# Token sums of squares on TensorE: one stationary block of 128 columns replaced by two blocks of 64

## The chip, the core and the metric

The kernel runs on one core of a Trainium2 chip. The metric is the device time of one execution in microseconds (us); three executions of the kernel before took 2959.12, 2959.41 and 2960.02 us.

## What is computed

The reference is two blocks of a transformer-like model on 512 tokens of 1024 features, all in float32. The first block has two layers, each a mixer (dilated attention, then a gated linear recurrence) and a gated feed-forward network; the second has two layers of three attention branches (compressed, selected and windowed; forgetting; memory) that are gated and merged. What matters here is that nearly every stage is normed:

```python
def rms_norm(x, g):
    xf = x.astype(jnp.float32)
    y = xf * lax.rsqrt(jnp.mean(xf * xf, axis=-1, keepdims=True) + RMS_EPS)
    return (y * g.astype(jnp.float32)).astype(x.dtype)

def _rmsnorm(x, g): ...            # the same, eps 1e-6; also per head of 64 or 128 for queries and keys
```

The mean runs over the features, and the kernel holds features on the partitions. So each mean needs a sum over partitions, for every token.

## The kernel before, in words

Activations lie feature-major: a tile has 128 features on the partitions and 512 tokens (256 for the memory) along the free axis, and eight such chunks hold the 1024 features. Every weight comes as a "unit" of 128 x 1024, 432 units in all, in the fixed order of `unit_order`. SyncE loads the units into three slots, GpSimd splits each into a high and a low float32r part (lines 2497 and 2501), and TensorE multiplies it (`pe_unit`, lines 421 to 423): for each of eight chunks high x high, high x low, low x high, each a matmul of 128 stationary columns and 512 (or 256) moving ones. A slot comes free when TensorE has used it.

Sums over the features are made on TensorE. ScalarE squares a chunk (or a head's tile), and the squares are the stationary operand, 128 tokens at a time; the moving operand is a column of ones, so the sum of each token lands on its own partition of one PSUM column. The operands are plain float32, and each such call shows in the trace as two weight loads and two matmuls. Three places do this:

- `pe_sum_tokens` (line 461), for the norms ahead of the layers and of the memory. In `pe_norm_start` the loop runs over chunks k: TensorE multiplies the first two weight units with chunk k (lines 448, 449, 453), then adds the squares of chunk k (four tiles of 128 tokens). It waits for ScalarE's high part (line 535), VectorE's low part (line 550) and the square (line 540). ScalarE has two squares in turn for the norms "ffn0", "lru" and "ffn1", and waits ahead of the square of chunk k for the sum of chunk k - 2. For the norms "attn" and the second block's layer 1, VectorE adds the squares of chunks 0 to 6 first, so that only two loops are left. The memory's norm has two tiles of 128 tokens and is spread over the projections (`pe_memory`), two chunks at a step.
- `pe_add_tokens` (line 527), for the norm behind each mixer and each feed-forward network of the first block (`pe_post_begin`): one loop over the sum of seven squares, three warming matmuls (line 507), one loop over the last square, ten more warming matmuls, and then the factor, found by VectorE (line 564 and on), is spread over the partitions.
- `pe_later`, branch "sums" (line 1537), for each query or key tile of the second block's projections. The moving operand is one column of ones for heads of 128, and two columns that select halves of the partitions for heads of 64. A loop of four tiles (two for memory keys) stands between two projections of 24 matmuls each.

`start` is given for the first tile's matmul, later ones add to or overwrite their own columns of the bank, and the last matmul of a loop signals `tokens_summed`, for which VectorE waits to find the factor (`dve_norm_factor`, `dve_post_begin`, and the groups of the projections).

A few other matmuls already use less than 128 rows or columns, none of them touched: line 1853 (31 stationary columns, a sum for the compressed keys, right behind a loop of line 1537), line 1858 (31 rows), line 1863 (64 columns) and line 1565 (32 rows).

Of the kernel before, what the change touches and what calls it, by code (L numbers as in the profile page):

```python
# [14 lines left out]
P = 128  # L15
# [440 lines left out]
        yield  # L456


def pe_sum_tokens(pe, c, bank, sq, n_tiles, first, last, key):
    for t in range(n_tiles):  # L460
        m = pe.matmul(bank[:, t:t + 1], sq[:, t * P:t * P + P], c.ones[:, 0:1], start=first and t == 0, stop=last, skip_group_check=True)  # L461
    c.s.tokens_summed.on(m, key)


# [6 lines left out]
def pe_norm_sum(pe, c, z, k):  # L471
    if z.added and k < DC - 1:
        return
    b = c.bank[z.banks[0]]
    if z.added:
        pe.wait_ge(*c.s.squares_added[z.name, DC - 2])
        pe_sum_tokens(pe, c, b, z.square(0), z.n_tiles, True, False, (z.name, 0))
    pe.wait_ge(*c.s.squared[z.name, k])
    pe_sum_tokens(pe, c, b, z.square(k), z.n_tiles, k == 0, k == DC - 1, (z.name, k))
# [30 lines left out]
def pe_post_begin(pe, c, name):  # L510

    b, sums = POST_BANKS[name == "attn_out"]
    pe.wait_ge(*c.s.squares_added[name, DC - 2])
    pe_add_tokens(pe, c, c.bank[sums], c.acc, True)
    pe_warm(pe, c, b, 3)
    pe.wait_ge(*c.s.squared[name, DC - 1])
    c.s.tokens_summed.on(pe_add_tokens(pe, c, c.bank[sums], c.sq[(DC - 1) % 2], False), ("post", name))
    pe_warm(pe, c, b, 10)
    pe.wait_ge(*c.s.bank_copied[name, DC - 1])
    pe.wait_ge(*c.s.factor_found["post", name])  # L520
    pe_spread(pe, c, c.bank[6], c.narrow, TT, ("post", name))
    pe_warm(pe, c, b, 10)


def pe_add_tokens(pe, c, bank, sq, first):
    for t in range(TT):
        m = pe.matmul(bank[:, t:t + 1], sq[:, t * P:t * P + P], c.ones[:, 0:1], start=first and t == 0, stop=not first, skip_group_check=True)
    return m


# [968 lines left out]
def pe_free(pe, c, b):  # L1499

    if c.free[b]:
        pe.wait_ge(*c.free[b])


def pe_projections(pe, c, layer):
    z, zm = c.layer_norm(layer), c.memory_norm(layer)
    every, groups = slots(c)
    compressed, memory = pe_compressed(pe, c, layer), pe_memory(pe, c, zm)
    c.free = {b: None for b in range(8)}
    pe_norm_start(pe, c, z, [("z", layer, m) for m in range(3)])  # L1510
    for m in range(SLOTS_TWO + 1):
        if m < SLOTS_TWO:
            s = every[m]
            if m >= 3:
                pe_free(pe, c, m % 4)
                if m == 11:
                    pe.wait_ge(*c.s.lo_done[zm.name, DC - 1])
                    pe.wait_ge(*c.s.wide_ready[zm.name])
                hi, lo = (zm.hi, zm.lo) if s.memory else (z.hi, z.lo)
                pe_project(pe, c, ("z", layer, m), c.bank[m % 4][:, 0:s.n], hi, lo)  # L1520
            c.free[m % 4] = c.s.squared["ep", layer, m] if s.kind in ("q", "k") else c.s.evicted["z", layer, m]
        for what, s in later(every, groups, m):
            pe_later(pe, c, layer, what, s)
        if m >= 4:
            next(compressed, None)
            next(memory, None)
            next(memory, None)


def pe_later(pe, c, layer, what, s):  # L1530
    if what == "sums":
        pe.wait_ge(*c.s.squared["ep", layer, s.m])
        pe_free(pe, c, 7)
        rhs = c.kk[:, K_HALF:K_HALF + 2] if s.heads == 2 else c.ones[:, 0:1]
        for t in range(s.tiles):
            col = s.group.col + s.at + t * s.heads
            m = pe.matmul(c.bank[7][:, col:col + s.heads], c.ep_sq[s.turn % 2][:, t * P:t * P + P], rhs, start=t == 0, stop=True, skip_group_check=True)  # L1537
        c.s.tokens_summed.on(m, ("ep", layer, s.m))
    elif what == "factors":
        c.free[7] = c.s.factor_found["ep", layer, s.last]  # L1540
    elif what == "spread":
        pe.wait_ge(*(c.s.widened[layer, s.m] if s.heads == 2 else c.s.factor_found["ep", layer, s.group.last]))
        pe_free(pe, c, 6)
        for t in range(s.tiles):
            r = c.ep_wide[s.m % 2][:, t * P:t * P + P] if s.heads == 2 else s.group.r[:, s.at + t:s.at + t + 1].to_broadcast([P, P])
            m = pe.matmul(c.bank[6][:, t * P:t * P + P], r, c.ident[:, :], is_transpose=True)
        c.s.factor_spread.on(m, ("ep", layer, s.m))
        c.free[6] = c.s.stored["ep", layer, s.m]
    elif what == "rope":
        pe.wait_ge(*(c.s.stored["ep", layer, s.m] if s.kind == "k" else c.s.bank_copied["z", layer, s.m] if s.kind == "q" else c.s.evicted["z", layer, s.m]))  # L1550
        pe_free(pe, c, 5)
        c.s.rotated.on(pe.matmul(c.bank[5][:, :], c.kk[:, K_ROT:K_ROT + P], s.dst, start=True, stop=True), (layer, s.m))
        c.free[5] = c.s.dve_step["rot", layer, s.m]
    elif what == "turn":
        pe.wait_ge(*c.s.evicted["z", layer, s.m])
        pe_free(pe, c, 4)
        for t in range(s.tiles):
            m = pe.matmul(c.bank[4][:, t * P:t * P + P], c.ep_vt[s.turn % 2][:, t * P:t * P + P], c.ident[:, :], is_transpose=True)
        c.s.rows_turned.on(m, (layer, s.m))
        c.free[4] = c.s.rows_out[layer, s.m]  # L1560
    elif what == "gates":
        pe.wait_ge(*c.s.act_step["gates", layer])
        pe_free(pe, c, 4)
        for t in range(TT):
            m = pe.matmul(c.bank[4][:, t * 32:t * 32 + 32], c.gs[0:32, t * P:t * P + P], c.ident[0:32, 0:32], is_transpose=True)
        c.s.rows_turned.on(m, (layer, s.m))
        c.free[4] = c.s.gate_rows[layer]
# [1176 lines left out]
```

## Time and profile before

| | |
|---|---|
| median of three executions | 2959.41 us |
| the profiled execution, its own time | 2957.38 us |
| its span, first to last instruction | 2955.9 us |
| TensorE matmuls, busy | 2913.9 us (99%), 15096 matmuls |
| TensorE weight loads, busy | 2451.5 us (83%) |
| GpSimd, busy | 1934.9 us (65%) |
| VectorE, busy | 1511.9 us (51%) |
| ScalarE, busy | 838.7 us (28%) |
| DMA | 85 GB/s on average |

How to read it: the profile comes from one execution; its own time lies 1.5 us above the span. PE are matmuls, PEld weight loads, which overlap matmuls. Durations of matmuls include the way through the array and are modelled, so the distance from one start to the next tells the rate. In the timeline, instructions of one line that overlap or adjoin are merged, with a count.

### The profile page before, as it was taken

The numbers are of one execution on the slowest core, as the hardware profiler recorded it, in microseconds if no ns is written. First come the engines' busy times: TensorE is split into PE (matmuls) and PEld (weight loads), VectorE is DVE, ScalarE is ACT, GpSimd is POOL, SyncE is SP. The second block draws the span as 40 slices with busy tenths as digits, with TensorE's granted clock in tenths as the row PEclk, the third lists the DMA queues.
The fourth block names the chain that finished last, engine by engine and source line by source line (L and its number), as shares of the span: only waits on it lengthen the run. The fifth ranks groups of instructions, "written<-read, shape, count | busy, mean of one in ns | idle before, by whom it ended". The sixth has DMA issues, their size and how long they took to land.

```text
span 2955.9 us, 41384 instructions
## 1 busy us (share of the span) xinstructions
PE 2913.9 (99%) x15096; PEld 2451.5 (83%) x15096; DVE 1511.9 (51%) x3195; ACT 838.7 (28%) x1963; POOL 1934.9 (65%) x2192
## 2 busy tenths in 40 slices
PE   9999999999999999999999999999999999999999
PEld 8888888888888878888888888888888888888887
DVE  3444345577711775777124736663234654673332
ACT  1221223322211533222012226562102214563110
POOL 6656554899977788999775861226778673213776
PEclk9999999999999999999999999999999999999999
DMA  4222221222222222222323320112233331111222
GB/s 147 82 90 82 88 86 59 79 100 93 100 96 90 79 86 75 97 100 99 107 86 129 107 86 30 37 37 72 100 114 114 104 100 61 37 36 44 93 94 92
DMA packets 71497, 251.99 MB, mean 85 GB/s; under 512 B 8576, under 2 KB 9600, under 8 KB 70528
## 3 DMA queue, kind: packets, MB, share of 16 engines
q1 hardware_dynamic: 66976, 234.91, 23.8%
q10 hardware_dynamic: 4320, 14.42, 1.3%
q8 instruction: 123, 2.02, 0.3%
q14 instruction: 78, 0.64, 0.1%
HBM read 239.87 MB, written 2.10 MB: 82 GB/s over the span
## 4 chain that ended last, share of the span: by engine, by line
PE 91%; DVE 4%; POOL 2%; issue 2%; ACT 1%; DMA 0%; DVEq 0%; ACTq 0%; SPq 0%; POOLq 0%
PE bank L421 24%; PE bank L423 24%; PE bank L422 24%; PE bank L2148 4%; PE bank L2133 2%; POOL w_lo L2501 1%; PE bank L461 1%; PE bank L448 1%; PE bank L453 1%; PE bank L1537 1%; PE bank L449 1%; PE bank L2114 1%; DVE at_st L2241 1%; POOL w_hi L2497 1%; PE bank L1833 0%
## 5 line engine op out<-in xcount | busy, mean ns | idle before, releaser
L2501 POOL TENSOR_TENSOR w_lo<-w_raw,w_hi 128x256 fp32r<-128x256 f32 x1728 | 1401.0, 841 | 36.1
L2497 POOL TENSOR_SCALAR w_hi<-w_raw 128x1024 fp32r<-128x1024 f32 x432 | 491.3, 1137 | 954.2 <-PE bank L423 859.7
L421 PE MATMUL bank<-in_hi,w_hi 128*128 128x512 f32 x1408 | 554.7, 394 | 0.7 <-POOL w_lo L2501 0.7
L423 PE MATMUL bank<-in_hi,w_lo 128*128 128x512 f32 x1408 | 548.9, 390 | 0.0
L422 PE MATMUL bank<-in_lo,w_hi 128*128 128x512 f32 x1408 | 548.4, 390 | 0.0
L421 PE MATMUL bank<-z_hi,w_hi 128*128 128x512 f32 x976 | 391.9, 402 | 0.0
L423 PE MATMUL bank<-z_hi,w_lo 128*128 128x512 f32 x976 | 381.0, 390 | 0.0
L422 PE MATMUL bank<-z_lo,w_hi 128*128 128x512 f32 x976 | 380.2, 390 | 0.0
L423 PEld LDWEIGHTS bank<-in_hi,w_lo 128*128 128x128 f32 x1408 | 264.3, 188 | 55.4
L421 PEld LDWEIGHTS bank<-in_hi,w_hi 128*128 128x128 f32 x1408 | 264.6, 188 | 53.8 <-issue 1.1
L422 PEld LDWEIGHTS bank<-in_lo,w_hi 128*128 128x128 f32 x1408 | 264.7, 188 | 52.7
L423 PEld LDWEIGHTS bank<-z_hi,w_lo 128*128 128x128 f32 x976 | 183.2, 188 | 39.2
L422 PEld LDWEIGHTS bank<-z_lo,w_hi 128*128 128x128 f32 x976 | 183.6, 188 | 38.7 <-issue 2.9
L421 PEld LDWEIGHTS bank<-z_hi,w_hi 128*128 128x128 f32 x976 | 183.5, 188 | 38.3 <-issue 2.9
L2241 DVE TENSOR_REDUCE at_st<-bank 128x1 f32<-128x256 f32 (+4 forms) x256 | 113.3, 442 | 144.2 <-PE bank L2116 70.7
L2161 ACT ACTIVATE at_pt<-bank 128x256 f32<-128x256 f32 (+3 forms) x256 | 104.3, 407 | 169.8 <-PE bank L2133 167.7
L421 PE MATMUL bank<-ffn_hidden_hi,w_hi 128*128 128x512 f32 x384 | 149.7, 390 | 0.0
L423 PE MATMUL bank<-ffn_hidden_hi,w_lo 128*128 128x512 f32 x384 | 149.5, 389 | 0.0
L422 PE MATMUL bank<-ffn_hidden_lo,w_hi 128*128 128x512 f32 x384 | 149.5, 389 | 0.0
L683 DVE TENSOR_TENSOR out_squares<-out_squares,square 128x512 f32<-128x512 f32 x28 | 28.7, 1024 | 230.7 <-ACT square L674 230.5
L1188 DVE TENSOR_TENSOR ffn_raw<-bank,factor_wide 128x512 f32<-128x512 f32 x96 | 65.4, 684 | 116.2 <-PE bank L423 107.7
L2403 DVE TENSOR_TENSOR merge_g<-bank,z_factor_wide 128x512 f32<-128x512 f32 x48 | 32.2, 686 | 140.5 <-PE bank L423 140.5
(459 smaller groups left out, 5136.9 us busy)
## 6 DMA issues: line engine op xcount, KB each, us to landing
w_raw<-in_units SPq DMA_DIRECT2D x434, 512.0 KB, 3.4
o_all<-in_cmp_w ACTq DMA_DIRECT2D x4, 1024.0 KB, 5.8
x_res<-in_x ACTq DMA_DIRECT2D x4, 512.0 KB, 7.9
bias<-in_bias ACTq DMA_DIRECT2D x8, 256.0 KB, 2.6
mem_in<-in_mem ACTq DMA_DIRECT2D x2, 1024.0 KB, 7.8
nsa_q_hi<-nsa_q_hi SPq DMA_DIRECT2D x16, 128.0 KB, 2.3
nsa_q_lo<-nsa_q_lo SPq DMA_DIRECT2D x16, 128.0 KB, 2.3
out<-x_res ACTq DMA_DIRECT2D x4, 512.0 KB, 2.6
```

Of the source, the lines that this page charges most:

```text
L421: pe.matmul(out, hi[:, w], rh, start=start and n == 0, stop=False)
L422: pe.matmul(out, hi[:, w], rl, start=False, stop=False)
L423: last = pe.matmul(out, lo[:, w], rh, start=False, stop=stop and n == len(tiles) - 1)
L448: pe.matmul(out, c.w_hi[(first + u) % SLOTS][:, w], hi[:, k, :], start=k == 0, stop=False)
L1188: c.s.evicted.on(dve.tensor_tensor(c.raw[half][:, :], c.bank[2 * (n % 3) + half][:, :], z.wide, ALU.mult), ("up", layer, n, half))
L2133: m = pe.matmul(b[:, s * P:s * P + P], p[:, s * P:s * P + P], c.ident[:, :], is_transpose=True)
L2148: m = pe.matmul(o, pt[:, s * P:s * P + P], v, start=s == 0, stop=s == len(values) - 1)
L2161: c.s.turned_out.on(act.activation(c.at_pt[t.index % 3][:, 0:t.keys], c.bank[3 + t.index % 2][:, 0:t.keys], ACT.Copy), t.t)
L2241: dmax = step.on(dve.reduce_max(st[:, 0:t.heads], logits, AX_X))
L2403: c.s.evicted.on(dve.tensor_tensor(g[j], c.bank[j][:, :], z.wide, ALU.mult), ("merge", layer, i, j))
L2497: d = c.s.unit_hi.on(pool.tensor_scalar(c.w_hi[s][:, :], c.w_raw[s][:, :], 1.0, 0.0, ALU.mult, ALU.add))
L2501: last = pool.tensor_tensor(c.w_lo[s][:, w], c.w_raw[s][:, w], c.w_hi[s][:, w].bitcast(F32), ALU.subtract)
```

## The change

Every stationary block of 128 columns in the three places becomes two blocks of 64 columns, written to PSUM partitions 0 to 63 and 64 to 127 of the same column, by a new helper. For each tile the lower half comes first, then the upper half; `start` and `stop` are those of the full block, and the signal goes on the last matmul of the loop, which is an upper half.

```diff
+def pe_sum_halves(pe, bank, cols, sq, t, rhs, start, stop):
+
+    for h in range(0, P, P // 2):
+        m = pe.matmul(bank[h:h + P // 2, cols], sq[:, t * P + h:t * P + h + P // 2], rhs, start=start, stop=stop, skip_group_check=True)
+    return m
+
+
 def pe_sum_tokens(pe, c, bank, sq, n_tiles, first, last, key):
     for t in range(n_tiles):
-        m = pe.matmul(bank[:, t:t + 1], sq[:, t * P:t * P + P], c.ones[:, 0:1], start=first and t == 0, stop=last, skip_group_check=True)
+        m = pe_sum_halves(pe, bank, slice(t, t + 1), sq, t, c.ones[:, 0:1], first and t == 0, last)
     c.s.tokens_summed.on(m, key)
...
 def pe_add_tokens(pe, c, bank, sq, first):
     for t in range(TT):
-        m = pe.matmul(bank[:, t:t + 1], sq[:, t * P:t * P + P], c.ones[:, 0:1], start=first and t == 0, stop=not first, skip_group_check=True)
+        m = pe_sum_halves(pe, bank, slice(t, t + 1), sq, t, c.ones[:, 0:1], first and t == 0, not first)
     return m
...
             col = s.group.col + s.at + t * s.heads
-            m = pe.matmul(c.bank[7][:, col:col + s.heads], c.ep_sq[s.turn % 2][:, t * P:t * P + P], rhs, start=t == 0, stop=True, skip_group_check=True)
+            m = pe_sum_halves(pe, c.bank[7], slice(col, col + s.heads), c.ep_sq[s.turn % 2], t, rhs, t == 0, True)
         c.s.tokens_summed.on(m, ("ep", layer, s.m))
```

## Rows read from the trace of the kernel before

**Rows 1.** The page: busy us, share and instructions; the chain that ended last, by engine
```profile
PE 2913.9 (99%) x15096; PEld 2451.5 (83%) x15096; DVE 1511.9 (51%) x3195; ACT 838.7 (28%) x1963; POOL 1934.9 (65%) x2192
PE 91%; DVE 4%; POOL 2%; issue 2%; ACT 1%; DMA 0%; DVEq 0%; ACTq 0%; SPq 0%; POOLq 0%
```

**Rows 2.** Who waited for whom: us in total, times, longest us
```profile
PE bank L2148 <- DVE o_rows L2323: 7.1, 14, 0.8
...
POOL w_hi L2497 <- PE bank L423: 859.7, 306, 29.4
...
DVE bank L564 <- PE bank L527: 46.1, 4, 17.0
```

**Rows 3.** Lines 461, 527, 1537: stretch, length, PE, PEld busy, clock, DMA share, GB/s
```profile
0.00:2955.90 2955.90, 42.17 (x352) 45.14 (x352) 1.00 0.25 85
0.00:2955.90 2955.90, 7.59 (x64) 8.08 (x64) 1.00 0.25 85
0.00:2955.90 2955.90, 38.26 (x320) 41.77 (x320) 1.00 0.25 85
```

**Rows 4.** Timeline of a norm's start, matmuls, then loads: start us, duration us, count
```profile
955.76 0.40 PE L453 MATMUL bank<-in_lo,w_hi 128*128 128x512 f32 x1
956.00 0.17 PE L461 MATMUL bank<-ones,lru_t 128*128 128x1 f32 x1
956.03 0.36 PE L461 MATMUL bank<-ones,lru_t 128*128 128x1 f32 x2
956.81 0.48 PE L448 MATMUL bank<-in_hi,w_hi 128*128 128x512 f32 x1
957.13 0.40 PE L449 MATMUL bank<-in_hi,w_lo 128*128 128x512 f32 x1
...
956.00 0.86 PEld L461 LDWEIGHTS bank<-ones,lru_t 128*128 128x128 f32 x7
```

**Rows 5.** Timeline of another norm's start, TensorE
```profile
551.06 0.39 PE L449 MATMUL bank<-in_hi,w_lo 128*128 128x512 f32 x1
551.29 0.39 PE L453 MATMUL bank<-in_lo,w_hi 128*128 128x512 f32 x1
```

**Rows 6.** One norm's start: length, PE, PEld, DVE, ACT, POOL busy, clock, DMA
```profile
547.20:563.90 16.70, 16.70 (x107) 14.90 (x105) 9.37 (x12) 7.80 (x13) 9.68 (x7) 1.00 0.00 1
```

**Rows 7.** Timeline around line 1863, loads, then matmuls
```profile
1634.32 0.13 PEld L1863 LDWEIGHTS bank<-both_layers_cols,cmp_hidden 128*64 128x64 f32 x1 [1.78 <-DVE cmp_hidden L1926]
1634.37 0.14 PEld L1863 LDWEIGHTS bank<-both_layers_cols,cmp_hidden 128*64 128x64 f32 x1
...
1634.43 0.22 PE L1863 MATMUL bank<-both_layers_cols,cmp_hidden 128*64 128x64 f32 x1
1634.58 0.39 PE L421 MATMUL bank<-mem_hi,w_hi 128*128 128x256 f32 x1
1634.80 0.28 PE L422 MATMUL bank<-mem_lo,w_hi 128*128 128x256 f32 x1
1634.92 0.28 PE L423 MATMUL bank<-mem_hi,w_lo 128*128 128x256 f32 x1
```

**Rows 8.** Timeline around line 1853, matmuls, then loads
```profile
1610.82 0.25 PE L1537 MATMUL bank<-consts,ep_sq 128*128 128x2 f32 x1
1611.00 0.22 PE L1853 MATMUL bank<-consts,cmp_squares 128*31 128x2 f32 x2
1611.05 0.17 PE L1853 MATMUL bank<-consts,cmp_squares 128*31 128x2 f32 x1
1611.15 0.38 PE L461 MATMUL bank<-ones,mem_square 128*128 128x1 f32 x2
...
1610.99 0.13 PEld L1853 LDWEIGHTS bank<-consts,cmp_squares 128*31 128x31 f32 x2
```

**Rows 9.** Timeline around line 1858, matmuls
```profile
1618.31 0.25 PE L1537 MATMUL bank<-consts,ep_sq 128*128 128x2 f32 x1
1618.49 0.24 PE L1858 MATMUL bank<-ident,cmp_wide 31*128 31x31 f32 x1
```

## The prediction

> **What bounds the kernel now.** The first view is the page's table of busy shares [rows 1]: TensorE is busy for 99% of the span, at a granted clock of 1.00 over the whole of it (behind the counts in [rows 3]; the 2.4 GHz level), GpSimd for 65%, VectorE for 51%. A busy TensorE need not bind, so the second view is the chain that ended last [rows 1]: 91% of it is TensorE. The third is the list of what TensorE waited for [rows 2]: its longest entry is 7.1 us in total. So TensorE's own instruction stream is the time. What it spends is what the kernel takes, nearly everywhere.
>
> The fourth view is the busy time of single lines. Each sum over a 128-token tile shows as two loads and two matmuls, so the four tiles of a loop are the "x8" of its row [rows 4]. The busy times by line count 352 pairs on line 461, 64 on line 527 and 320 on line 1537 [rows 3], 736 together, in 104 runs of a loop over tiles. The fifth view is the timeline of one such loop in a norm's start [rows 4]: the last 512-column matmul starts at 955.76, the first sum matmul at 956.00, the matmul behind the eight at 956.81 and the one after that at 957.13. That is 1.37 us, of which two ordinary steps of 0.23 us (551.06 to 551.29 [rows 5]) would be there without the sums: a loop of eight costs 0.90 us, 0.112 a pair. The loads set this step: the moving operand has one column, and the loads stand 0.11 us apart (seven in a record of 0.86 us, one of them 0.19 long). The whole is 736 x 0.112 = 82 us, 2.8% of the span. Even in the norm starts, where VectorE and ScalarE feed the chunks, TensorE is busy for 16.70 of 16.70 us, against 9.4 and 7.8 us on those two [rows 6], so a microsecond more or less there counts too.
>
> **The change, part by part.**
>
> *More pairs, half as wide.* 736 pairs become 1472, each with 64 stationary columns. What a 64-column load costs is shown once [rows 7]: the two loads of line 1863 start at 1634.32 and 1634.37, so half of the 0.11 us for 128 columns; I take 0.055. Two 31-column loads and their matmuls fit between 1611.00 and 1611.15 [rows 8]. If the two halves are loaded one after the other, 1472 x 0.055 = 81 us: nothing is won or lost. I see no floor of the matmul step that would bind: the second sum matmul starts 0.03 us behind the first (956.03 [rows 4]), where its weights lie ready.
>
> *Entering and leaving the half-width form.* Here the rows show a price. After the last 128-column sum at 1610.82 the first 31-column matmul starts at 1611.00, 0.18 us later, where 0.11 is the rule; its load too starts only at 1610.99, so nothing was loaded ahead [rows 8]. The same 0.18 stands ahead of the 31-row matmul (1618.31 to 1618.49 [rows 9]), behind a wait on another engine, so I take it for the price of the array running empty and not for a late semaphore. On the way back, the second 31-column matmul starts at 1611.05 and the 128-column one at 1611.15, 0.10 later [rows 8]; behind the 64-column one it is 0.15 (1634.43 to 1634.58), and then the full load is exposed: the next step is 0.22 (to 1634.80), the one after 0.12 [rows 7].
>
> The Trainium skill, "TensorEngine Tiling (Array Packing)", Key Properties, says that changing the tiling mode drains TensorE, while changing only the tile within a mode does not. By that rule alone the sign of this change would be a loss as long as the loads are serial; the 0.18 us rows agree with it.
>
> Priced for a loop of eight pairs between 512-column matmuls. Before: 0.23 to the first sum, 0.03 to the second, 6 x 0.112 to the eighth, 0.93 in all. After: the last 512-column matmul has to run out. No row shows that; a bound from below is 0.18 plus the 0.12 by which its step exceeds a load-bound one (0.23 less 0.11), 0.30, and from above 0.18 plus its whole step, 0.41. I take 0.40, since the 0.18 row starts from a matmul that streams almost nothing. Then 16 loads x 0.055 = 0.88 to the last matmul: 1.28, which is +0.35. With four pairs the difference is the same within 0.01, since loads cost the same on both sides. Leaving: 0.10 to 0.18 by the rows above, I take 0.15 as the only 64-column row has, against 0.11 now: +0.04. The step behind it is 0.10 longer than its ordinary 0.12 there (0.22 [rows 7]), against 0.32 for 0.23 today (956.81 to 957.13 [rows 4]): +0.01, and I round to +0.06. Per visit +0.41.
>
> *How many visits.* 104 loops, but some follow each other with nothing between: the two of the attention norm, the two of the second block's second layer, the 16 of the memory norm in eight pairs, of which two stand right behind a loop of line 1537. That leaves 92 visits. Eight of their 184 sides already border on a 31-column, 31-row or 32-row group and pay a switch now (about -2 us), and four come from the 128-column warming matmuls of line 507 and four from short ones of the compression (about -1 us). 92 x 0.41 - 3 = +35 us.
>
> *Where it lands.* All visits are on TensorE's stream. The 44 of line 1537 lie between projections whose weights GpSimd has ready (its wait for TensorE is 859.7 us [rows 2]), so nothing absorbs them; the norm starts stretch from 2.28 us a chunk (six steps of 0.23 and a loop of 0.90) to about 2.68, still above the 1.3 us of VectorE (9.4 over the 16.70 / 2.28 chunks). The eight of line 527 stand ahead of VectorE's factor (line 564, 46.1 us of waiting [rows 2]), and TensorE waits for the spread of that factor, so their lateness is passed on in full. The signal of each sum stays on the last matmul of its loop. Behind it ScalarE waits to overwrite a square (line 540), with the high part of the next chunk queued behind; that ring is two squares deep and its period is TensorE's own 2.28 us, so it stretches with it and adds nothing. The added instructions (736 loads, 736 matmuls) need fetching; TensorE shows next to no idle time of that kind now, and I cost this at nothing. If that cover failed, TensorE would show idle time put down to issue.
>
> **The rivals.**
>
> *The two halves load side by side (0.33).* If the load of one half runs beside that of the other, 16 loads take 0.44 instead of 0.88 us a loop. Over 736 former pairs that is 736 x 0.055 = 40 us back, and the sum is 35 - 40 = -5 us, 2954 by the median; with the lower entry of 0.30 and exit of 0.10 it is -17, with the higher exit -2. It is measurably faster, by over 6 us, from a visit of 0.39 us down (92 x 0.39 - 3 - 40 = -7). For it: this is what the change has to live on, and the loads of consecutive pairs already overlap in the records (0.19 us long, 0.11 apart). Against it: no row has two halves in it, and two loads to one half still stand 0.055 apart [rows 7]. The Trainium skill, same page and section, states that different tiles can execute weight loads and matmuls in parallel; no run here shows it yet.
>
> *Each step from one half to the other costs (0.10).* A loop has seven such steps. If each pays what leaving costs beyond a load, 0.10 less 0.03, then 0.5 us a visit come on top: +45 us, about 3040. This is the far end of slower; it decides as soon as a change of half empties the array. The rows are silent.
>
> *No switch is paid (0.05).* Were the 0.18 us a late semaphore each time, the serial case gives 2959 and the parallel one 2919. Two places with the same number, behind waits on different engines [rows 8, 9], speak against it.
>
> *The change does not do what it says (0.02).* If a load for the upper half took the 0.11 us of a full one, the 736 added pairs would cost 82 us, 3042.
>
> **How the numbers follow.** The forecast (0.50): serial halves with a switch in and out. The sum is made against the profiled execution, 2957.4 us; the median of the three runs stands 2.0 us above, so 2957.4 + 35 + 2.0 = 2994. Its own range: 0.30 for the entry and 0.10 for the exit give 92 x 0.26 - 3 = +21; an exit of 0.18 and loads of 0.060 give 92 x 0.52 - 3 = +45: 2980 to 3004. The range for 8 in 10 has to reach into the side-by-side case, of which I keep what lies above 2946, and a little above the forecast's own: 2946 to 3010. It leaves out the fastest parallel cases and the two rivals near 3040. About 0.2% (6 us) is what a measurement of this kernel tells from no change. Faster by more: half of the side-by-side case, 0.16, and the parallel part of the no-switch case, 0.02, so 0.18. Within 0.2%: the other half less a bit, 0.14, and the rest of no-switch, 0.03, so 0.17. Slower: 0.50 + 0.10 + 0.02 and the tail of side by side, 0.65.
>
> **What the changed profile would show.** Groups of 128*64 with 1472 pairs in all on the helper's line. In a norm start: the first half-width matmul 0.30 to 0.41 us behind the last 512-column one, sixteen matmuls over 0.83 us (serial) or 0.4 us (side by side), the next 128-column one 0.10 to 0.18 behind, and a chunk's period of 2.6 to 2.7 us instead of 2.28. Starts of loads tell the first rival: two loads within 0.03 us and different halves. A first half-width matmul at 0.23 would refute the switch. The forecast is wrong if the sixteen take under 0.6 us or the entry costs nothing; GpSimd's wait for TensorE should grow by about the 35 us.

## The result and the profile after

| | before | after |
|---|---|---|
| median | 2959.26 us | 2944.79 us |
| range of four executions | 2956.99 to 2960.02 | 2941.93 to 2945.41 |
| the profiled execution | 2957.38 | 2944.40 |
| its span | 2955.9 | 2942.9 |

The ratio is 0.995, 95% interval 0.9933 to 0.9968: 14.5 us faster, where 35 us slower was forecast. That is half a per cent, and the interval does not reach 1. The page of the changed kernel, its span, busy shares and chain:

```profile
span 2942.9 us, 42856 instructions
PE 2902.9 (99%) x15832; PEld 2416.3 (82%) x15832; DVE 1515.8 (52%) x3195; ACT 839.2 (29%) x1963; POOL 1937.1 (66%) x2192
...
PE 91%; DVE 4%; POOL 2%; issue 2%; ACT 1%; DMA 0%; DVEq 0%; ACTq 0%; SPq 0%; POOLq 0%
```

TensorE still is the time: 91% of the chain, as in [rows 1]. The list of waits has the same heads as [rows 2], and GpSimd waits 9 us less for TensorE's line 423 (850.8 us for 859.7), where 35 us more were forecast:

```profile
PE bank L2155 <- DVE o_rows L2330: 7.2, 14, 0.8
...
POOL w_hi L2504 <- PE bank L423: 850.8, 304, 29.4
...
DVE bank L571 <- PE bank L462: 73.3, 10, 16.6
```

VectorE's wait for the sum (line 571 now, [rows 2] has it as line 564) is put together with that of the norm starts, since all sums now have the helper's line 462. That line's busy time over the span, with 1472 loads and 1472 matmuls for the 736 of [rows 3]:

```profile
0.00:2942.90 2942.90, 58.23 (x1472) 50.40 (x1472) 1.00 0.26 86
```

The timeline of a norm's start, matmuls, is to be read against [rows 4] (another norm, the same kind of loop). The third line is the last of the sixteen, from a narrower stretch:

```profile
545.95 0.40 PE L453 MATMUL bank<-in_lo,w_hi 128*128 128x512 f32 x1
546.28 0.63 PE L462 MATMUL bank<-ones,ffn_g 128*64 128x1 f32 x16
546.72 0.20 PE L462 MATMUL bank<-ones,ffn_g 128*64 128x1 f32 x1
546.84 0.50 PE L448 MATMUL bank<-in_hi,w_hi 128*128 128x512 f32 x1
547.18 0.40 PE L449 MATMUL bank<-in_hi,w_lo 128*128 128x512 f32 x1
```

From the last 512-column matmul to the second behind the sums it is now 547.18 - 545.95 = 1.23 us, where it was 1.37. It is made up of 0.33 to the first sum matmul, 0.44 to the last one (546.72), 0.12 to 0.13 out of the form, and 0.34. The loads of the same place:

```profile
546.28 0.14 PEld L462 LDWEIGHTS bank<-ones,ffn_g 128*64 128x64 f32 x2 [0.36 <-issue]
546.28 0.55 PEld L462 LDWEIGHTS bank<-ones,ffn_g 128*64 128x64 f32 x16 [0.36 <-issue]
```

The first row is the one to look at: two loads together take 0.14 us where one such load takes 0.13 [rows 7], so they begin some 0.01 us apart, and the two of line 1863 in [rows 7] began 0.05 apart. Two loads run at the same time. That they are a lower and an upper half the record does not say; the first experiment shows it. Ahead of them no load ran for 0.36 us, put down to issue: that is the switch, which is there too.

Added up over all 92 visits, from the start of the matmul ahead to that of the second one behind, 121.5 us became 107.4, 14.1 less. The span shrank by 13.0. The other microsecond is a balance of stretches at a lower granted clock. Counted between the same matmuls in both traces, a stretch in the second block's memory norm, where the kernel before has 1.00, cost 2.5 us, and one near 1075 us, which both kernels have, was shorter and gave 1.2 back. All engines' busy times in the first, the clock third from the right, then the second after and before:

```profile
2310.00:2320.00 10.00, 10.00 (x38) 8.35 (x38) 7.23 (x19) 3.55 (x5) 0.80 (x2) 0.66 0.17 52
...
1074.00:1081.00 7.00, 6.48 (x22) 5.23 (x23) 6.38 (x7) 1.97 (x4) 6.00 (x6) 0.76 0.24 78
...
1077.00:1084.00 7.00, 6.15 (x15) 4.87 (x16) 6.25 (x7) 2.29 (x5) 6.32 (x7) 0.51 0.22 76
```

### The profile page after: what moved, and what is told of

It reads as the page before. It is cut to its first block, busy times and chain, and to the rows that moved or that the text cites. A ratio compares the mean times of both kernels' runs of the same rounds, so it can differ in the third digit from the quotient of the medians.

```text
span 2942.9 us, 42856 instructions
## 1 busy us (share of the span) xinstructions
PE 2902.9 (99%) x15832; PEld 2416.3 (82%) x15832; DVE 1515.8 (52%) x3195; ACT 839.2 (29%) x1963; POOL 1937.1 (66%) x2192
## 4 chain that ended last, share of the span: by engine, by line
PE 91%; DVE 4%; POOL 2%; issue 2%; ACT 1%; DMA 0%; DVEq 0%; ACTq 0%; SPq 0%; POOLq 0%
PE bank L421 25%; PE bank L423 24%; PE bank L422 24%; PE bank L2155 4%; PE bank L462 2%; PE bank L2140 2%; PE bank L448 1%; POOL w_lo L2508 1%; PE bank L453 1%; PE bank L449 1%; PE bank L2121 1%; DVE at_st L2248 1%; PE bank L1840 1%; POOL w_hi L2504 1%; PE bank L1559 0%
## 5 line engine op out<-in xcount | busy, mean ns | idle before, releaser
L2504 POOL TENSOR_SCALAR w_hi<-w_raw 128x1024 fp32r<-128x1024 f32 x432 | 488.4, 1131 | 940.4 <-PE bank L423 850.8
```

The lines of the kernel that those rows point to most:

```text
L2504: d = c.s.unit_hi.on(pool.tensor_scalar(c.w_hi[s][:, :], c.w_raw[s][:, :], 1.0, 0.0, ALU.mult, ALU.add))
```

## The experiments

Every run was timed against the kernel before on the same chip, and ratios come with their 95% intervals. The median of the kernel before was 2957.42 us beside the first four (lower first, quarters, whole and half, merged chunks), 2958.89 beside the next four (a visit alone, whole chunks merged, the two last ones) and 2959.57 beside the runs of four and sixteen passes. "A loop" is that of four tiles in a norm's start, from the last 512-column matmul ahead to the second one behind: 1.36 us before, 1.22 after, as the middle value of 28 such places.

### Lower halves first, then upper halves

`pe_sum_half` makes the matmul of one half, h = 0 or 64. Against the changed kernel:

```diff
-    for t in range(n_tiles):
-        m = pe_sum_halves(pe, bank, slice(t, t + 1), sq, t, c.ones[:, 0:1], first and t == 0, last)
+    for h in (0, P // 2):
+        for t in range(n_tiles):
+            m = pe_sum_half(pe, bank, slice(t, t + 1), sq, t, c.ones[:, 0:1], first and t == 0, last, h)
```

and the same in the two other places.

> Same instructions as the changed kernel, other order: in each loop all lower halves first, then all upper halves. Theory A (the gain comes from loads of a lower and an upper half that stand next to each other in the stream and run side by side): now only one place per loop has two different halves adjacent, so 16 loads take about 16 x 0.055 = 0.88 us instead of the 0.44 measured, over 736 former pairs +40 us: about 2985 us, slower than before by about 26, and with it the case that the prediction called the likeliest is built. Theory B (TensorE fetches loads for the free half from further behind in its queue, in any order): no change, 2943 to 2947 us. Theory C (the gain is only the shorter load, halves never ran together): no change either, but starts of loads 0.027 us apart on average in one half.

Measured: 2964.28 us, ratio 1.0022 (1.0013 to 1.0031): 6.9 us above before, where the changed kernel is 14.5 below. The same instructions in another order cost 21 us. The profiled spans differ by 19.7 us, and 19.5 of it lie in the visits (126.9 us in all, against 107.4). The timeline, matmuls of the same norm's start:

```profile
546.69 0.40 PE L453 MATMUL bank<-in_lo,w_hi 128*128 128x512 f32 x1
547.02 0.89 PE L460 MATMUL bank<-ones,ffn_g 128*64 128x1 f32 x16
547.84 0.50 PE L448 MATMUL bank<-in_hi,w_hi 128*128 128x512 f32 x1
548.17 0.39 PE L449 MATMUL bank<-in_hi,w_lo 128*128 128x512 f32 x1
```

The sixteen now need 547.84 - 0.13 - 547.02 = 0.69 us instead of 0.44. So the gain hangs on the order: B and C, which expected no change, fall, and A has the direction but not the number (0.88 us and 2985 us). Eight loads of one half in a row stand 0.058 us apart, and only around the one change of half do two run together. The upper loads start some passes ahead of their turn, not from anywhere in the queue.

### Groups of four passes, and groups of sixteen

A pass is one load with its matmul; each half of a tile takes two. Lower and upper halves now change every two tiles, that is every four passes. Against the loops of the run above (the same in the two other places):

```diff
+def in_twos(n):
+    return [(h, t) for a in range(0, n, 2) for h in (0, P // 2) for t in (a, a + 1)]
...
-    for h in (0, P // 2):
-        for t in range(n_tiles):
+    for h, t in in_twos(n_tiles):
```

> As the changed kernel, but in runs of two tiles: four passes of lower halves, then four of upper halves. The run with all lower halves first showed that the upper half's loads start some four passes ahead of their turn (0.69 us a loop of four tiles, where 0.88 would be none and 0.44 all). Theory (TensorE takes up the other half's loads over a few entries of its queue, about four passes): groups of four are covered, 0.44 to 0.48 us a loop, 2943 to 2948 us. Rival (the loads only run side by side when the halves alternate by tile, and the shared part grows with the length of the groups): about 0.6 us, 2957 us.

Measured: 2945.30 us, ratio 0.9956 (0.9942 to 0.9969). The timeline:

```profile
546.34 0.65 PE L464 MATMUL bank<-ones,ffn_g 128*64 128x1 f32 x16
546.92 0.50 PE L448 MATMUL bank<-in_hi,w_hi 128*128 128x512 f32 x1
```

That is 546.92 - 0.13 - 546.34 = 0.45 us for the sixteen. Groups of four passes lose only 0.01 to 0.02 us a loop.

The other way, sixteen lower and then sixteen upper passes in the four norm starts that add every chunk, at odd k:

```diff
...
+        for h in (0, P // 2):
+            for j in (k - 1, k):
+                for t in range(TT):
+                    m = pe_sum_half(pe, b, slice(t, t + 1), z.square(j), t, c.ones[:, 0:1], j == 0 and t == 0, j == DC - 1, h)
...
```

> All lower halves first, and two chunks made together in the four norm starts, so that 16 lower passes stand ahead of 16 upper ones. Theory (a fixed reach of four to five passes, gained once at each change of half): (31 - 4.5) x 0.058 = 1.55 us from the first to the last matmul of such a visit, 2.34 us for the whole visit against 2 x 1.48 - 0.46 = 2.49 for two, so 16 x 0.15 = 2.5 us less than the run with all lower halves first: about 2962 us. Rival (a fixed share of the loads runs side by side): 0.79 of the serial time as there, 31 x 0.058 x 0.79 = 1.42 us, about 2960 us. The trace tells them apart, the time hardly.

Measured: 2965.19 us, ratio 1.0022 (1.0012 to 1.0031). The timeline:

```profile
548.62 0.39 PE L453 MATMUL bank<-in_lo,w_hi 128*128 128x512 f32 x1
548.94 1.82 PE L460 MATMUL bank<-ones,ffn_g 128*64 128x1 f32 x32
550.69 0.50 PE L448 MATMUL bank<-in_hi,w_hi 128*128 128x512 f32 x1
551.02 0.39 PE L449 MATMUL bank<-in_hi,w_lo 128*128 128x512 f32 x1
```

1.62 us from the first to the last (550.69 - 0.13 - 548.94), against 31 x 0.058 = 1.80 in a row: 0.18 saved. With eight and eight it was 15 x 0.058 = 0.87 against 0.69: again 0.18. So a change of half gains a fixed amount, worth about three passes, and not a share of the group; the share rival (1.42) falls, and my four to five passes were too many. The time missed too: a pair of loops is 551.02 - 548.62 = 2.40 us against 2 x 1.48 - 0.46 = 2.50, some 1.5 us for all 16, but the median is no lower than with eight and eight (2965.19 and 2964.28, ratio 1.0022 both).

### Four blocks of 32 columns

```diff
-    for h in range(0, P, P // 2):
-        m = pe.matmul(bank[h:h + P // 2, cols], sq[:, t * P + h:t * P + h + P // 2], rhs, start=start, stop=stop, skip_group_check=True)
+    for h in range(0, P, P // 4):
+        m = pe.matmul(bank[h:h + P // 4, cols], sq[:, t * P + h:t * P + h + P // 4], rhs, start=start, stop=stop, skip_group_check=True)
```

> Four blocks of 32 columns side by side in place of two of 64, everything else as in the changed kernel. Theory A with four loads side by side: a 32-column load needs about 0.027 us, and neighbours start 0.006 to 0.007 us apart, so a pass over four quarters takes about 0.03 us in place of 0.058; a loop of eight passes drops from 0.44 to about 0.22 to 0.25 us, with the price of a visit unchanged: 92 x -0.2 = -18 us, about 2926. Rival: only two loads run at a time, or each matmul start costs 0.025 us or more: four starts take 0.06 to 0.1 us and the time is 2945 to 2965.

Measured: 2929.47 us, ratio 0.9902 (0.9888 to 0.9915), 28.0 us below before. The timeline:

```profile
545.10 0.40 PE L453 MATMUL bank<-in_lo,w_hi 128*128 128x512 f32 x1
545.43 0.43 PE L462 MATMUL bank<-ones,ffn_g 128*32 128x1 f32 x32
545.79 0.50 PE L448 MATMUL bank<-in_hi,w_hi 128*128 128x512 f32 x1
546.12 0.39 PE L449 MATMUL bank<-in_hi,w_lo 128*128 128x512 f32 x1
```

The visit is 1.02 us, with the same 0.33 in front; the 32 matmuls take 0.26 us (545.79 - 0.10 - 545.43; the way out is 0.10 here). The loads at its start:

```profile
545.43 0.14 PEld L462 LDWEIGHTS bank<-ones,ffn_g 128*32 128x32 f32 x5 [0.36 <-ACT ffn_g L547]
```

Each of these takes 0.11 us, so five begin within 0.03 us: four loads run side by side. The visits sum to 88.0 us, 19.4 less than with halves, but the span shrank by 14.2 only. TensorE now waits for GpSimd's low part of a unit, in the projections of the second block. The total of that wait with halves, then with quarters, and 20 us around one of its places:

```profile
PE bank L421 <- POOL w_lo L2508: 0.7, 1, 0.7
...
PE bank L421 <- POOL w_lo L2508: 4.0, 3, 1.6
...
1655.00:1675.00 20.00, 18.36 (x121) 14.85 (x120) 10.23 (x25) 3.01 (x6) 19.60 (x23) 1.00 0.45 131
```

GpSimd is busy for 19.60 of 20 us there: over the span it has time to spare, in this stretch it has none, and 3.3 of the saved microseconds go to it. The remaining 1.9 us fit the clock: in this execution it stood at its lower level for 13.7 us, and for 10.2 in the changed kernel's, the last two microseconds of each left out.

### The price of a visit alone

The kernel before, with one 64-column block more behind each of the three kinds of loop, into a column that nothing reads. The sums are the whole ones of before.

```diff
+def pe_visit(pe, c, bank, col, sq):
+    return pe.matmul(bank[0:P // 2, col:col + 1], sq[:, 0:P // 2], c.ones[:, 0:1], start=False, stop=True, skip_group_check=True)
...
+    m = pe_visit(pe, c, bank, 15, sq)
     c.s.tokens_summed.on(m, key)
```

> The kernel before (whole blocks of 128 columns) with one 64-column sum more behind each of the 104 loops, into an unused column: a visit to the half-width form without any gain from it. If the visit has the price read in the changed kernel: 0.18 us from a one-column matmul, 0.06 to 0.08 for the two passes, 0.13 out, 0.34 for the next step, in place of 0.11 and 0.32: 0.29 us a loop, 104 x 0.29 = +30 us, about 2988 us. Rival (no price, only the added loads): 208 x 0.055 = +11 us, about 2969. If the granted clock falls to its lower level more often too, as in the kernel with whole and half tiles alternating, more than 2990.

Measured: 3004.68 us, ratio 1.0168 (1.0145 to 1.0191), with executions from 2999.8 to 3018.6. Timeline at full clock, and behind the dots further on in the same norm's start:

```profile
549.53 0.40 PE L453 MATMUL bank<-in_lo,w_hi 128*128 128x512 f32 x1
549.77 0.95 PE L465 MATMUL bank<-ones,ffn_g 128*128 128x1 f32 x8
550.64 0.28 PE L460 MATMUL bank<-ones,ffn_g 128*64 128x1 f32 x2
550.85 0.50 PE L448 MATMUL bank<-in_hi,w_hi 128*128 128x512 f32 x1
551.19 0.40 PE L449 MATMUL bank<-in_hi,w_lo 128*128 128x512 f32 x1
...
565.12 0.63 PE L448 MATMUL bank<-in_hi,w_hi 128*128 128x512 f32 x1
565.54 0.63 PE L449 MATMUL bank<-in_hi,w_lo 128*128 128x512 f32 x1
```

551.19 - 549.53 = 1.66 us a loop: 0.30 more than 1.36, as expected. That makes 104 x 0.295 = 31 us. The other 15 us of the median (30 of the profiled execution, at 3018.61 the longest of the five) lie where the profile shows a lower granted clock. The busy times of that norm's start, then the clock as third from the right:

```profile
549.00:579.00 30.00, 29.81 (x128) 26.06 (x129) 10.41 (x18) 8.47 (x14) 10.66 (x9) 0.66 0.00 1
```

0.66 is a mixture of the two levels, 2.4 and 1.2 GHz. At 565 us the 512-column matmuls stand 0.42 apart instead of 0.23. Within it TensorE is busy all the time, and the clock stays low for some 20 us:

```profile
551.00:572.00 21.00, 21.00 (x74) 18.12 (x74) 7.73 (x10) 6.28 (x11) 6.83 (x5) 0.52 0.00 1
```

### Whole and half tiles in turn

```diff
-    for h in range(0, P, P // 2):
+    w = P // 2 if t % 2 else P
+    for h in range(0, P, w):
```

(with w in place of P // 2 in the line behind it)

> Tiles 0 and 2 of each loop stay whole (128 columns), tiles 1 and 3 are done in halves: two visits to the half-width form per loop instead of one, and half of the loads side by side. Theory with the price of a visit (0.18 us from a one-column matmul into the form, 0.13 out of it, then one exposed load): a loop of four tiles costs 1.48 us from the last 512-column matmul to the second behind it, against 1.36 before and 1.22 in the changed kernel; 80 such loops give about +9 on before, about 2969 us. Rival (no price for a visit, only the saved loads count): half of the gain is left, about 2952 us.

Measured: 2983.28 us, ratio 1.0084 (1.007 to 1.0098). A loop costs 1.51 us, 0.03 more than expected, and the visits sum to 135.7 us, 14.2 above before: 5 more than expected, part of it because some visits fall into stretches at the lower clock. The rest of the 28.6 us by which the profiled span is longer is again the clock, for instance in the second block's memory norm (stretches of 10 us, all engines, clock third from the right):

```profile
2305.00:2315.00 10.00, 10.00 (x60) 8.42 (x60) 0.72 (x1) 2.18 (x5) 4.79 (x6) 0.83 0.42 123
2315.00:2325.00 10.00, 10.00 (x53) 9.17 (x54) 2.71 (x7) 2.95 (x8) 3.05 (x5) 0.61 0.40 139
```

The kernel before has 1.00 in both. The price of visits explains half of what this run lost; the other half is the clock, which I had not foreseen.

### Fewer visits

In the four norm starts that add every chunk the sums of two chunks are made together:

```diff
+    chunks = [k]
+    if not z.added and z.n_tiles == TT:
+        if k % 2 == 0:
+            return
+        chunks = [k - 1, k]
+    for j in chunks:
+        pe.wait_ge(*c.s.squared[z.name, j])
+        pe_sum_tokens(pe, c, b, z.square(j), z.n_tiles, j == 0, j == DC - 1, (z.name, j))
```

> Halves as in the changed kernel, but in the four norm starts that add every chunk (both feed-forward norms, the recurrence's and the second block's first) the sums of chunks k-1 and k are made together at odd k: 16 visits fewer, same sums. Price of a visit as read in the changed kernel (two loops apart 2 x 1.22 us, two joined 1.68 plus two ordinary steps of 0.23: 0.30 us a visit): 16 x 0.30 = -4.9 us, about 2940. Rival (the two squares that ScalarE has in turn become the bound, since it now waits longer for the sum of chunk k - 2): TensorE waits for squares and the gain is gone, 2945 or more.

Measured: 2941.68 us, ratio 0.994 (0.9927 to 0.9954). A pair of loops is 1.69 us as expected, which makes 4.8 us over 16 visits. But it is 15.7 us below before where the changed kernel is 14.5 below: 1.2 arrived at the median, and 1.1 in the profiled execution. Beside the one near 1070 us that execution has three stretches at the lower clock, at 1585, 1766 and 2466 us, which cost 1.5 us each, counted between the same matmuls. None lies in a merged norm start, and around the last two TensorE makes no sums at all. Less what the changed kernel itself loses at 2310 us, I estimate that the clock took some 2.5 of the 3.6 us that did not arrive; the rest stays open. The control, with whole blocks:

> Control for the merged chunks: the kernel before, with whole blocks, and the sums of two chunks made together at odd k in four norm starts. Theory (merging saves visits to another form, nothing else): no visits here, so no change, 2956 to 2959 us. Rival (merging helps or hurts by itself, through ScalarE's two squares or the order): a change of 3 us or more either way.

Measured: 2961.74 us, ratio 1.001 (1.0001 to 1.0019): 2.9 us slower, with no visit to save. In the profiled execution a merged norm start has a stretch at the lower clock, which the kernel before does not have [rows 6]; a second one, of the same length, lies at 1600 us, in the projections, and each cost 1.6 to 1.9 us:

```profile
551.00:556.00 5.00, 5.00 (x22) 4.10 (x20) 3.72 (x4) 1.32 (x3) 3.71 (x4) 0.66 0.00 0
```

So what the saved visits give is partly lost at the lower clock. That longer loops of sums are what lowers it is not shown: four of these five stretches lie outside the merged norm starts, and the next two runs merge as much or more and have none but the one near 1070 us. With quarters:

> Four blocks of 32 columns and merged chunks. Two visits apart cost 2 x 1.02 us with quarters, joined 1.30 plus two ordinary steps of 0.23: 0.29 us less a visit, 16 x 0.29 = -4.6 us on the 2929.5 us of quarters alone: about 2925. Rival: the saved time goes back through stretches at the lower granted clock, as most of it did when chunks were merged with halves: 2928 to 2931.

Measured: 2923.69 us, ratio 0.9883 (0.987 to 0.9897): 35.2 us below before against 28.0 of quarters alone, 7 us more where 4.6 was expected. In this profile the clock fell once only, near 1070 us, as in the kernel before; in that of quarters alone it stood low twice more, and that fits the 2.6 us above the expected. Then the sums of neighbouring query and key tiles as well:

```diff
+            if what == "sums" and not held and m < SLOTS_TWO and every[m].kind in ("q", "k") and s.m != s.group.last:
+                held.append(s)
+                continue
+            if what == "sums":
+                for h in held:
+                    pe_later(pe, c, layer, what, h)
+                held.clear()
             pe_later(pe, c, layer, what, s)
```

> As the one with quarters and merged chunks, and the sums of two neighbouring query or key tiles of the projections are made together too: nine pairs in each layer of the second block, 18 visits fewer. 18 x 0.29 = -5.2 us more: about 2920. Rival: the sums come one projection later and ScalarE, with two squares in turn, holds up TensorE: the same as without, 2925 or more.

Measured: 2920.48 us, ratio 0.9871 (0.9857 to 0.9884): 3.2 us more, of 5.2 expected; why 2 us are missing was not taken apart. A norm's start in it:

```profile
546.68 0.40 PE L453 MATMUL bank<-in_lo,w_hi 128*128 128x512 f32 x1
547.01 0.71 PE L462 MATMUL bank<-ones,ffn_g 128*32 128x1 f32 x64
547.65 0.51 PE L448 MATMUL bank<-in_hi,w_hi 128*128 128x512 f32 x1
548.00 0.39 PE L449 MATMUL bank<-in_hi,w_lo 128*128 128x512 f32 x1
```

Less the two ordinary steps, the sums of two chunks cost 548.00 - 546.68 - 0.46 = 0.86 us here, against 2 x 0.90 in the kernel before. This version is the fastest of all: 38 us below before, where the changed kernel is 14.5 below.

## Why the prediction was wrong

The step that failed is the choice of the likeliest case, "serial halves with a switch in and out", over "the two halves load side by side". They run side by side, with a step of 0.058 us for a lower and an upper load together; the records of the changed kernel show two loads at a time, and the order of the halves shows which, since the same instructions with all lower halves first are 21 us slower. That moves the sum by 736 x 0.055 = 40 us, the amount that the rival named. The sign that the prediction had named for being wrong, sixteen matmuls in under 0.6 us, is there: 0.44. The rival that came true had a chance of 0.33, and the range was cut at 2946, within that rival's own: with the lower bounds of entry and exit the prediction puts it at -17 us, 2942 (its own terms give 21 - 40 = -19, 2940). The measured 2944.79 lies between that and the rival's central 2954, because the entry came out near its lower bound.

Point by point:

- **What bounds the kernel** was right. The 14.1 us that the visits lost are, but for one, the span's. GpSimd's wait for TensorE, which was to grow with the forecast, shrank by 9 us. That the weights are always ready behind the projections holds for this change and no longer for quarters, where TensorE waits 3.3 us more for them.
- **A 64-column load at 0.055 us** was right: 0.058 in the runs of equal halves. That no floor of the matmul binds was right.
- **Entering costs a switch** was right in kind and too dear in size. I took 0.40 us behind a 512-column matmul, near the upper bound, because the 0.18 us row started from a matmul that streams almost nothing. It is 0.33 in the timeline after (545.95 to 546.28), near the lower bound of 0.30, the 0.18 plus what the step exceeds the load-bound one. The reasoning that chose the upper bound was not backed by a row, and 92 x 0.07 = 6 us hang on it.
- **Leaving** is 0.13 instead of 0.15, and the step behind it 0.34 as I had it. With both corrections, serial halves would have been 0.33 + 0.88 + 0.13 + 0.34 = 1.68 us, +0.31 a visit or about +25 us. The sign of the likeliest case would have been kept, but 10 of its 35 us were mis-sized terms.
- **Short loops lose.** In a loop of two tiles (four passes before, eight half ones after) the switch costs more than the loads save. Two timelines of the same place, before and after, in the second block's projections:

```profile
1652.15 0.28 PE L423 MATMUL bank<-mem_hi,w_lo 128*128 128x256 f32 x1
1652.27 0.50 PE L1537 MATMUL bank<-ones,ep_sq 128*128 128x1 f32 x4
1652.64 0.47 PE L421 MATMUL bank<-z_hi,w_hi 128*128 128x512 f32 x1
1652.95 0.39 PE L422 MATMUL bank<-z_lo,w_hi 128*128 128x512 f32 x1
```

```profile
1642.58 0.28 PE L423 MATMUL bank<-mem_hi,w_lo 128*128 128x256 f32 x1
1642.79 0.40 PE L462 MATMUL bank<-ones,ep_sq 128*64 128x1 f32 x8
1643.12 0.50 PE L421 MATMUL bank<-z_hi,w_hi 128*128 128x512 f32 x1
1643.45 0.39 PE L422 MATMUL bank<-z_lo,w_hi 128*128 128x512 f32 x1
```

0.80 us before (1652.95 - 1652.15), 0.87 after (1643.45 - 1642.58). Eight visits are of this kind, +0.6 us together; the forecast had the same difference for short and long loops, which holds only while loads are serial.
- **The other rivals** fell: a change of half costs nothing (the sixteen take 0.44 us), a visit is not free (+0.30 us by itself), and upper halves load in half the time.
- **Stretches at the lower clock** were in no case of mine. In the changed kernel they take about 1 of 14 us on balance; in the run with a visit behind whole loops they were 15 of 46.
- **The Trainium skill**: "TensorEngine Tiling (Array Packing)", Key Properties, has both halves of what happened, the drain on a change of mode and the loads of different tiles in parallel. This trace agrees with both: 0.33 us to the first sum matmul where an ordinary step is 0.23, and 0.058 us for two loads. I gave weight to the first because rows showed it, and a chance of 0.33 to the second because none did; that no row has two halves in it says nothing for or against it, and I counted it as evidence against.

## What to carry to other kernels

A small matmul whose moving operand has a column or two costs its weight load, and column blocks in different halves or quarters of the array load at the same time if they stand close to each other in the stream: alternate them. Groups of four passes lost next to nothing here; groups of eight lost the whole gain. Count what a visit costs (here some 0.30 us, as much as halves save on three tiles) and make visits few and long. Read spare time of the next engine by stage: GpSimd, with 850 us of waiting in all, took back 3.3 of the 19.4 us that quarters saved. When the trace lacks the very thing that a change relies on, its absence is no evidence, and a choice of sign should not rest on it.

## What the runs showed of the hardware that was not expected

- A lower and an upper load take 0.058 us together, as much as one alone; four blocks of 32 columns take about 0.035 us together (the 32 matmuls in 0.26 us).
- TensorE starts loads for the other half about three passes ahead of their turn: 0.18 us saved at the one change of half, with eight or with sixteen passes on each side.
- Stretches of 3 to 20 us at the lower clock (1.2 GHz) come with TensorE busy throughout (21.00 of 21.00 us at 0.52 in the run with a visit behind whole loops), and the changed kernel's stretch at 2310 us came behind 20 us in which TensorE was busy for 20.00. Others follow stretches with some idle time. The two runs with the most time in visits (136 and 165 us) stood 44 and 83 us at the lower clock, and the executions of the second spread by 19 us; the other kernels stood there for 7 to 18 us, and among them it does not follow the visits. What brings the clock down stays open: it was not tried apart.
